# Splitting every weight tile on GpSimd in pieces of 256 columns

## The chip, the cores and the metric

The kernel runs on one core of one Trainium2 chip. The metric is device microseconds of one execution, and the number that stands for a kernel is the median of its runs. One execution is also profiled, and every row of this document is from such a profile. Engines are called as the profile calls them: PE (TensorE matmuls), PEld (its weight loads), DVE (VectorE), ACT (ScalarE), POOL (GpSimd) and SP (SyncE, which only issues DMAs here).

## The reference, cut to what matters

Two small transformer stacks run one after the other on 512 latent tokens and 256 context tokens, with a model width of 1024 in float32. The first has a mixer with a chunk MLP and differential attention ("even"), a windowed attention with sinks ("odd"), and a SwiGLU feed-forward behind each; the second has a gated linear recurrence ("hg") and a latent attention ("mla").

```python
def swiglu(h, w_in, w_out):
    g, u = jnp.split(h @ w_in, 2, axis=-1)
    return (jax.nn.silu(g) * u) @ w_out
...
    for l in range(DEPTH):
...
        h = h + g1 * y
        h = h + g2 * swiglu(modulate(h, norm2_g[l], sh2, sc2), ffn_w_in[l], ffn_w_out[l])
        if need_ctx:
            hc = hc + cg1 * yc
            hc = hc + cg2 * swiglu(modulate(hc, norm2_g[l], csh2, csc2), ffn_w_in[l], ffn_w_out[l])
    return rmsnorm(h, final_g)
```

What matters for the change is that every one of these products `h @ w` is large, in float32, and has its own weights, which come from memory once.

## The kernel before

**A product in three.** A float32 matmul is made of three matmuls in the rounded type fp32r. Each operand is written as high + low, where high is the value rounded to fp32r and low the rest, and the sum high·high + high·low + low·high is accumulated in PSUM. The activations' two parts come from ACT (high: a copy, L1557) and DVE (low: a subtraction, L2111, done by `out_low`). The weights' two parts come from POOL: that is `split` (L497 to L503), which multiplies a tile by ones into a tile of the rounded type (high, L500), drains, and subtracts the high tile from the original into the place of the original (low, L502). A weight tile has 128 partitions and 1024 columns.

**The streams.** SP loads the weights of a stage in the order of their use into a ring of four slots, `ringA` (five slots, `ringB`, for the stages even and hg), as soon as PE has released a slot (`readA`). POOL waits for the tile's landing, splits it, and increments `splitA`; PE waits for that count, multiplies, and releases the slot with its last matmul of it. The high parts lie in the ring that the stage doesn't load (`ringB_r` for a stage of ringA, so slot s of one goes with slot s of the other).

**The stages** run in the order of `ORDER`: even, even_out, ffn_in0, ffn_out0, odd, odd_out, ffn_in1, ffn_out1, hg, hg_out, mla_low, mla, mla_out. Layer 0 has 768 token columns, layer 1's feed-forward and the last product have 512. In hg the weights are split by ACT and DVE, so POOL rests there; in mla POOL splits one gate tile of four for each head (`split_gates`, L521 and L523).

**The feed-forward's input rounds** (`ffn_in`): eleven rounds a layer, each of four tiles. The first two tiles (a gate and an up tile) are taken together, contraction block by contraction block, so PE needs both splits at the start of the pair, and releases both slots only at its end. The third and fourth tile follow one after the other. **The output products** (`out_product`, L701): two halves of four output blocks; in the second half the last four contraction blocks, two slots, are kept for the end and are taken output block by output block, so that the last slot is needed six matmuls after that tail begins. In ffn_out1 and mla_out the width is 512, a half has twelve and eight tiles, and one tile stands against two of DVE's L2111.

Each engine runs its own written-out order and only semaphores join them; nothing is scheduled by a planner.

Of the kernel before, what the change touches and what calls it, by code (L numbers as in the profile page):

```python
# [6 lines left out]
F32 = mybir.dt.float32  # L7
# [3 lines left out]
ALU = mybir.AluOpType  # L11
# [3 lines left out]
P = 128  # L15
D = 1024
DC = D // P
LAT, CTX = 512, 256
# [71 lines left out]
def build(nc, streamA, streamB, streamC, x_in, ctx2_in, smalls_in, consts_in, lvl_in, sgu_in, out):  # L90
    with ExitStack() as ctx:
# [5 lines left out]
        def sem(name):  # L97
            if name not in sems:
                sems[name] = ctx.enter_context(nc.semaphore(name))
            return sems[name]  # L100
# [35 lines left out]
        def C(name):  # L136
            return consts[:, CONST[name][0]:CONST[name][1]]
# [4 lines left out]
        ident, ones = C("ident"), C("ones")  # L142
# [29 lines left out]
        def readA_after(name, g, k):  # L172
            return RA + START_A[name] + g * COUNT[name][1] + k + 1

        def mla_landed(h, e):

            return 16 * (START_A["mla"] // RA + 1) + (h - e) * 8
# [8 lines left out]
        def gate_high(e):  # L186

            return x_r[:, 4 * e:4 * e + 4, LAT:T]
# [5 lines left out]
        def readB_after(name, g, k):  # L194
            return RB + START_B[name] + g * RB + k + 1

        def landedA_at(name, g, k):
            return 16 * ((START_A[name] + k) // RA + 1) + g * (16 * COUNT[name][1] // RA)
# [7 lines left out]
        def landedB_at(name, g):  # L206
            return 16 * (START_B[name] // RB + 1) + g * 16
# [108 lines left out]
        def high_slot(name, s):  # L316

            return (s + 3) % RA if name == "mla_out" else s
# [175 lines left out]
        @block.gpsimd  # L494
        def _(pool):

            def split(ring, ring_r, slot, high_r, high_slot, done):  # L497

                high = high_r[:, high_slot, :]
                nc.gpsimd.tensor_tensor(high, ring[:, slot, :], ones[:, 0:1].broadcast_to([P, D]), ALU.mult)  # L500
                pool.drain()
                nc.gpsimd.tensor_tensor(ring_r[:, slot, :], ring[:, slot, :], high.bitcast(F32), ALU.subtract) \  # L502
                    .then_inc(sem(done), 1)  # L503

            def split_A(name):
                with pool.Fori(0, COUNT[name][0]) as g:
                    for k in range(COUNT[name][1]):
                        s = k % RA
                        pool.wait_ge(landedA[s], landedA_at(name, g, k))
                        if name == "mla_out" and k == 1:  # L510
                            pool.wait_ge(sem("source_ready"), 6)
                        split(ringA, ringA_r, s, ringB_r, high_slot(name, s), "splitA")

            def split_gates():

                pool.wait_ge(readA, readA_after("mla_low", 0, 3))
                with pool.Fori(0, HEADS // 2) as g:
                    for e in range(2):
                        pool.wait_ge(landedA[2 * e + 1], mla_landed(g * 2 + e, e))
                        tile, low = (r[:, 2 * e + 1, :].rearrange("p (a b) -> p a b", b=CTX) for r in (ringA, ringA_r))  # L520
                        nc.gpsimd.tensor_tensor(gate_high(e), tile, ones[:, 0:1].unsqueeze(1).broadcast_to([P, 4, CTX]), ALU.mult)  # L521
                        pool.drain()
                        nc.gpsimd.tensor_tensor(low, tile, gate_high(e).bitcast(F32), ALU.subtract).then_inc(sem("splitA"), 1)  # L523

            def split_B(name):
                with pool.Fori(0, COUNT[name][0]) as g:
                    for s in range(RB):
                        pool.wait_ge(landedB[s], landedB_at(name, g))

                        pool.wait_ge(readB, readB_after(name, g, s - (RB - RH if s < RB - RH else RH)))  # L530
                        split(ringB, ringB_r, s, ringA_r, s % RH, "splitB")

            pool.wait_ge(sem("consts_in"), 16)
            split_B("even")
            pool.wait_ge(sem("ev_exp"), 48)
            split_A("even_out")
            split_A("ffn_in0")
            split_A("ffn_out0")
            split_A("odd")
            pool.wait_ge(sem("od_p"), 60)  # L540
            split_A("odd_out")
            split_A("ffn_in1")
            split_A("ffn_out1")
            pool.wait_ge(sem("hg_o"), HEADS)
            split_A("hg_out")
            split_A("mla_low")
            split_gates()
            pool.wait_ge(sem("ml_pl"), 8 * HEADS)
            split_A("mla_out")
# [2310 lines left out]
```

## Time and profile before

| | us |
|---|---|
| median of the 3 runs | 3603.28 (3601.2 to 3607.29) |
| the profiled execution | 3601.43 |
| its span, first to last instruction | 3599.6 |
| PE busy in it | 3338.3 (93%) |
| DVE busy | 1917.3 (53%) |
| ACT busy | 1167.4 (32%) |
| POOL busy | 1049.6 (29%) |

The profiled execution lies 1.85 us under the median. The busy shares are means over thirteen stages with different limits: POOL has nothing to do for the 1021 us of hg, and more than half of the time to do in the feed-forward of layer 1. A row of a timeline gives the start in us from the span's beginning, the duration, the engine, the line, and the tiles as out<-in; in brackets is the idle time of the engine before it, and what ended it.

### The profile page before, as it was taken

How to read it: one execution, taken by the hardware profiler on the slowest of the kernel's cores; microseconds unless marked ns; L12 is line 12 of the kernel's file. 1: busy time of each engine (PE TensorE's matmuls, PEld its weight loads, DVE VectorE, ACT ScalarE, POOL GpSimd, SP SyncE). 2: the span in 40 equal slices, each digit the busy share in tenths (PEclk: the TensorE clock that was granted, in tenths of full speed). 3: DMA queues.
4: the chain of work that ended last, by engine and by line, in shares of the span. 5: the costliest groups of instructions: out<-in, count | busy, mean ns of one | idle time of the engine just before them, and what ended most of it. 6: DMA issues, size and time to landing. Idle time of an engine off the chain costs nothing.

```text
span 3599.6 us, 54095 instructions
## 1 busy us (share of the span) xinstructions
PE 3338.3 (93%) x21476; PEld 2766.1 (77%) x21476; DVE 1917.3 (53%) x2937; ACT 1167.4 (32%) x1881; POOL 1049.6 (29%) x476
## 2 busy tenths in 40 slices
PE   6998899999998879999999999999997897999988
PEld 4776788888886657777788888888886786777766
DVE  4455520002336654025757878787878443565656
ACT  3443221111223532101244343434342222455542
POOL 2331544545533036678600000000000541111125
PEclk9999999999999989999999999999997987999999
DMA  6222223333211024444311111111112111111112
GB/s 252 85 80 106 102 97 115 118 121 130 82 53 36 13 77 170 163 165 170 106 65 51 52 51 52 50 46 45 43 41 94 42 65 47 36 41 41 35 59 82
DMA packets 83007, 294.69 MB, mean 82 GB/s; under 512 B 8208, under 2 KB 10256, under 8 KB 81936
## 3 DMA queue, kind: packets, MB, share of 16 engines
q1 hardware_dynamic: 76096, 274.30, 21.8%
q10 hardware_dynamic: 6736, 17.83, 1.3%
q8 instruction: 138, 2.26, 0.3%
q14 instruction: 37, 0.30, 0.0%
HBM read 275.32 MB, written 16.78 MB: 81 GB/s over the span
## 4 chain that ended last, share of the span: by engine, by line
PE 33%; DVE 13%; DVEq 4%; issue 1%; ACT 1%; ACTq 0%
PE ps L568 10%; PE ps L701 7%; PE ps L1236 5%; DVE arena L2416 3%; DVE arena L2412 2%; DVEq L2407 2%; DVE rstd L2422 2%; DVE arena L2406 2%; PE ps L1279 2%; DVE arena L2403 1%; PE ps L1304 1%; PE ps L1160 1%; PE ps L1323 1%; PE ps L1150 1%; DVEq L2460 1%
## 5 line engine op out<-in xcount | busy, mean ns | idle before, releaser
L500 POOL TENSOR_TENSOR ringB_r<-ringA,consts 128x1024 fp32r<-128x1024 f32 x200 | 403.5, 2017 | 1900.5 <-PE ps L1160 1021.3
L568 PE MATMUL ps<-x_r,ringB_r 128*128 128x512 f32 (+1 forms) x2616 | 732.2, 349 | 14.0 <-DVE a_r L1999 14.0
L568 PE MATMUL ps<-x_r,ringA_r 128*128 128x512 f32 (+1 forms) x2616 | 740.7, 353 | 3.4 <-DVE rstd L2422 2.5
L502 POOL TENSOR_TENSOR ringA_r<-ringA,ringB_r 128x1024 fp32r<-128x1024 f32 x200 | 493.8, 2469 | 28.9 <-issue 0.7
L568 PEld LDWEIGHTS ps<-x_r,ringB_r 128*128 128x128 f32 x2616 | 415.4, 189 | 90.5 <-issue 24.2
L568 PEld LDWEIGHTS ps<-x_r,ringA_r 128*128 128x128 f32 x2616 | 414.2, 189 | 73.7 <-DVE rstd L2422 6.0
L701 PE MATMUL ps<-a_r,ringB_r 128*128 128x512 f32 (+1 forms) x1440 | 362.5, 360 | 21.9 <-DVE a_r L2111 11.6
L568 PE MATMUL ps<-a_r,ringA_r 128*128 128x512 f32 x1472 | 378.1, 338 | 0.0
L2186 DVE TENSOR_TENSOR arena<-arena,ps 128x768 f32 (+1 forms) x44 | 36.1, 821 | 585.4 <-PE ps L568 371.7
L568 PE MATMUL ps<-a_r,ringB_r 128*128 128x512 f32 (+1 forms) x1144 | 345.5, 357 | 0.0
L701 PEld LDWEIGHTS ps<-a_r,ringB_r 128*128 128x128 f32 x1440 | 240.0, 191 | 66.4 <-DVE a_r L2111 21.5
L2111 DVE TENSOR_TENSOR a_r<-arena,a_r 128x768 fp32r<-128x768 f32 (+1 forms) x120 | 175.3, 1500 | 185.1 <-ACT a_r L1557 185.1
L568 PEld LDWEIGHTS ps<-a_r,ringA_r 128*128 128x128 f32 x1472 | 224.7, 188 | 32.8
L701 PE MATMUL ps<-a_r,ringA_r 128*128 128x512 f32 x720 | 219.0, 358 | 0.0
L568 PEld LDWEIGHTS ps<-a_r,ringB_r 128*128 128x128 f32 x1144 | 189.6, 190 | 30.1
L701 PE MATMUL ps<-arena_r,ringB_r 128*128 128x512 f32 (+1 forms) x768 | 195.8, 364 | 7.8 <-DVE arena_r L2111 7.8
L1557 ACT ACTIVATE a_r<-arena 128x768 fp32r<-128x768 f32 (+1 forms) x120 | 82.8, 731 | 286.6 <-PE ps L701 281.3
L1236 PE MATMUL ps<-arena_r 128*128 128x256 f32 (+1 forms) x768 | 147.7, 319 | 9.2 <-DVE arena_r L2559 6.8
L701 PEld LDWEIGHTS ps<-arena_r,ringB_r 128*128 128x128 f32 x768 | 129.1, 192 | 33.4 <-issue 9.0
L2111 DVE TENSOR_TENSOR arena_r<-arena,arena_r 128x768 fp32r<-128x768 f32 (+1 forms) x64 | 89.6, 1428 | 108.5 <-ACT arena_r L1557 108.5
L521 POOL TENSOR_TENSOR x_r<-ringA,consts 128x1024 fp32r<-128x1024 f32 x16 | 30.3, 1893 | 376.1 <-DMA ringA<-streamA 376.1
L1236 PEld LDWEIGHTS ps<-arena_r 128*128 128x128 f32 x768 | 123.4, 194 | 20.0 <-issue 7.6
(360 smaller groups left out, 5600.0 us busy)
## 6 DMA issues: line engine op xcount, KB each, us to landing
ringA<-streamA SPq DMA_DIRECT2D x232, 512.0 KB, 3.5
arena<-streamC SPq DMA_DIRECT2D x136, 512.0 KB, 6.9
ringB<-streamB SPq DMA_DIRECT2D x100, 512.0 KB, 3.5
x_scratch<-x ACTq DMA_DIRECT2D x8, 1024.0 KB, 6.6
x<-x_in SPq DMA_DIRECT2D x2, 3072.0 KB, 12.2
x<-x_scratch SPq DMA_DIRECT2D x3, 2048.0 KB, 8.7
a<-streamC SPq DMA_DIRECT2D x8, 512.0 KB, 12.6
x_scratch<-x ACTq DMA_DIRECT2D x2, 1536.0 KB, 7.8
```

The source lines that it names most:

```text
L500: nc.gpsimd.tensor_tensor(high, ring[:, slot, :], ones[:, 0:1].broadcast_to([P, D]), ALU.mult)
L502: nc.gpsimd.tensor_tensor(ring_r[:, slot, :], ring[:, slot, :], high.bitcast(F32), ALU.subtract) \
L568: mm = nc.tensor.matmul(ps[:, bank + half, 0:tn], wk, src[:, k, t], start=k == 0 and i == 0, stop=k == DC - 1 and i == 2)
L701: mm = nc.tensor.matmul(ps[:, 2 * n + half, 0:tn], w, src[:, t], start=k == 0 and i == 0, stop=k == nk - 1 and i == 2)
L1236: mm = nc.tensor.matmul(out, w, src, start=start and i == 0, stop=stop and i == 2, skip_group_check=True)
L1279: mm = nc.tensor.matmul(ps[:, 7, :], w, src[:, k, 0:LAT], start=k == 0 and i == 0, stop=k == DC - 1 and i == 2)
L1557: nc.scalar.activation(out_ring(name, p, chunk.shape[-1])[0], chunk, ACT.Copy).then_inc(sem("out_high"), 1)
L2111: TT(low, chunk, high.bitcast(F32), ALU.subtract).then_inc(sem("out_low"), 1)
L2406: TT(halves(H["ql"][:, p, :], h), halves(B["q"], h), P_queries, ALU.mult).then_inc(sem("hg_lvl"), 1)
L2407: dve.drain()
L2412: TT(S_keys, S_keys, both_ways(P_, 0, T + 2 * h - 1, h, True), ALU.mult)
L2416: TT(P_queries, P_queries, both_ways(P_, h, T - 1, h, True), ALU.mult)
```

## The change

Both instructions of a split become four, over 256 columns each: first the four multiplications, then the drain, then the four subtractions, of which the last one increments the semaphore. The gate tiles of mla are cut in the same way. No wait, no count and no buffer is changed, and PE, DVE, ACT and SP execute the same instructions in the same order as before.

```diff
-            def split(ring, ring_r, slot, high_r, high_slot, done):
-
-                high = high_r[:, high_slot, :]
-                nc.gpsimd.tensor_tensor(high, ring[:, slot, :], ones[:, 0:1].broadcast_to([P, D]), ALU.mult)
+            def split(ring, ring_r, slot, high_r, high_slot, done, n=D // 4):
+
+                parts = [slice(at, at + n) for at in range(0, D, n)]
+                for t in parts:
+                    nc.gpsimd.tensor_tensor(high_r[:, high_slot, t], ring[:, slot, t], ones[:, 0:1].broadcast_to([P, n]), ALU.mult)
                 pool.drain()
-                nc.gpsimd.tensor_tensor(ring_r[:, slot, :], ring[:, slot, :], high.bitcast(F32), ALU.subtract) \
-                    .then_inc(sem(done), 1)
+                for t in parts:
+                    last = nc.gpsimd.tensor_tensor(ring_r[:, slot, t], ring[:, slot, t], high_r[:, high_slot, t].bitcast(F32),
+                                                   ALU.subtract)
+                last.then_inc(sem(done), 1)
...
-                        nc.gpsimd.tensor_tensor(gate_high(e), tile, ones[:, 0:1].unsqueeze(1).broadcast_to([P, 4, CTX]), ALU.mult)
+                        for i in range(4):
+                            nc.gpsimd.tensor_tensor(gate_high(e)[:, i, :], tile[:, i, :], ones[:, 0:1].broadcast_to([P, CTX]), ALU.mult)
                         pool.drain()
-                        nc.gpsimd.tensor_tensor(low, tile, gate_high(e).bitcast(F32), ALU.subtract).then_inc(sem("splitA"), 1)
+                        for i in range(4):
+                            last = nc.gpsimd.tensor_tensor(low[:, i, :], tile[:, i, :], gate_high(e)[:, i, :].bitcast(F32), ALU.subtract)
+                        last.then_inc(sem("splitA"), 1)
```

POOL's rows for the first two tiles of a round of ffn_in1, before the change (the branch is the head of the loop, ringB_r the high part, ringA_r the low one; the waits on `landedA0` and `landedA1` are those for the tiles' landing):

```order
L506 UNCONDITIONAL_BRANCH
L506 ISA
L500 TENSOR_TENSOR ringB_r<-ringA,consts 128x1024 [waits landedA0]
L502 TENSOR_TENSOR ringA_r<-ringA,ringB_r 128x1024
L500 TENSOR_TENSOR ringB_r<-ringA,consts 128x1024 [waits landedA1]
L502 TENSOR_TENSOR ringA_r<-ringA,ringB_r 128x1024
```

The same two tiles with the change:

```order
L509 UNCONDITIONAL_BRANCH
L509 ISA
L501 TENSOR_TENSOR ringB_r<-ringA,consts 128x256 [waits landedA0]
L501 TENSOR_TENSOR ringB_r<-ringA,consts 128x256 x3
L504 TENSOR_TENSOR ringA_r<-ringA,ringB_r 128x256 x4
L501 TENSOR_TENSOR ringB_r<-ringA,consts 128x256 [waits landedA1]
L501 TENSOR_TENSOR ringB_r<-ringA,consts 128x256 x3
L504 TENSOR_TENSOR ringA_r<-ringA,ringB_r 128x256 x4
```

Four instructions have become sixteen, in the same place, behind the same waits; the loops of all other stages change alike, and ffn_out1 and mla_out run the same rows with more tiles to a loop.

## Rows read from the trace of the kernel before

**Rows 1.** The page, busy time of the engines: us (share of the span) xinstructions.

```profile
PE 3338.3 (93%) x21476; PEld 2766.1 (77%) x21476; DVE 1917.3 (53%) x2937; ACT 1167.4 (32%) x1881; POOL 1049.6 (29%) x476
```

**Rows 2.** Timeline of POOL in ffn_in1, two tiles with no DVE work beside them.

```profile
1476.90 1.89 POOL L500 TENSOR_TENSOR ringB_r<-ringA,consts 128x1024 fp32r<-128x1024 f32 x1 [6.64 <-DMA ringA<-streamA]
1478.93 2.39 POOL L502 TENSOR_TENSOR ringA_r<-ringA,ringB_r 128x1024 fp32r<-128x1024 f32 x1
1481.28 1.90 POOL L500 TENSOR_TENSOR ringB_r<-ringA,consts 128x1024 fp32r<-128x1024 f32 x1
1483.32 2.39 POOL L502 TENSOR_TENSOR ringA_r<-ringA,ringB_r 128x1024 fp32r<-128x1024 f32 x1
```

**Rows 3.** Timeline of POOL in ffn_out1.

```profile
1699.33 2.66 POOL L502 TENSOR_TENSOR ringA_r<-ringA,ringB_r 128x1024 fp32r<-128x1024 f32 x1
1701.95 2.34 POOL L500 TENSOR_TENSOR ringB_r<-ringA,consts 128x1024 fp32r<-128x1024 f32 x1
1704.44 2.66 POOL L502 TENSOR_TENSOR ringA_r<-ringA,ringB_r 128x1024 fp32r<-128x1024 f32 x1
```

**Rows 4.** Timeline of DVE in the same stretch of ffn_out1.

```profile
1700.93 1.61 DVE L2111 TENSOR_TENSOR a_r<-arena,a_r 128x512 fp32r<-128x512 f32 x1 [1.20 <-ACT a_r L1557]
...
1702.46 2.38 DVE L2111 TENSOR_TENSOR a_r<-arena,a_r 128x512 fp32r<-128x512 f32 x1
```

**Rows 5.** Timeline of PE in ffn_in1, where a round's pair begins.

```profile
1485.23 0.39 PE L568 MATMUL ps<-a_r,ringB_r 128*128 128x512 f32 x1
1485.45 0.39 PE L568 MATMUL ps<-x_r,ringA_r 128*128 128x512 f32 x1
1485.76 0.50 PE L568 MATMUL ps<-x_r,ringB_r 128*128 128x512 f32 x1
```

**Rows 6.** Timeline of POOL in ffn_out1, first and last tile of 24.

```profile
1652.01 1.89 POOL L500 TENSOR_TENSOR ringB_r<-ringA,consts 128x1024 fp32r<-128x1024 f32 x1 [10.65 <-DMA ringA<-streamA]
...
1776.53 2.40 POOL L502 TENSOR_TENSOR ringA_r<-ringA,ringB_r 128x1024 fp32r<-128x1024 f32 x1
```

**Rows 7.** The chain that ended last, end of ffn_out1: start us, us, what.

```profile
1782.77 9.12 PE ps L701 x39
1791.89 1.68 PE ps L635 x16
1793.57 0.80 PE ps L701 x3
```

**Rows 8.** Timeline of POOL in mla_out, second and last tile of 16.

```profile
3486.61 1.89 POOL L500 TENSOR_TENSOR ringB_r<-ringA,consts 128x1024 fp32r<-128x1024 f32 x1 [2.23 <-DVEq L2622]
...
3565.16 2.40 POOL L502 TENSOR_TENSOR ringA_r<-ringA,ringB_r 128x1024 fp32r<-128x1024 f32 x1
```

**Rows 9.** Timeline of PE in mla_out, near its end.

```profile
3571.62 0.73 PE L701 MATMUL ps<-arena_r,ringB_r 128*128 128x512 f32 x2
```

**Rows 10.** PE's waits in four stretches: even_out, odd, odd_out, ffn_out1 (total, times, longest).

```profile
PE ps L701 <- DVEq L2302: 5.3, 1, 5.3
...
PE ps L1019 <- DVE arena L2332: 6.1, 1, 6.1
PE ps L1019 <- ACT arena L1661: 5.7, 1, 5.7
...
PE ps L1042 <- DVE arena L2354: 6.3, 3, 3.3
...
PE ps L701 <- DVE a_r L2111: 8.8, 4, 4.8
```

**Rows 11.** DVE's groups at the starts of even_out, odd, odd_out, mla: busy us, mean ns.

```profile
L2111 DVE TENSOR_TENSOR a_r<-arena,a_r 128x768 fp32r<-128x768 f32 x4 | 11.2, 2868 | 0.0
...
L2332 DVE TENSOR_TENSOR arena<-arena 128x512 f32<-128x512 f32 x2 | 4.4, 2224 | 0.1
L2344 DVE TENSOR_TENSOR st<-smalls,st 128x2 f32<-128x2 f32 x1 | 2.3, 2305 | 0.0
...
L2354 DVE TENSOR_SCALAR arena<-arena,st 128x640 f32<-128x640 f32 x2 | 5.0, 2508 | 0.2
...
L2555 DVE TENSOR_TENSOR arena<-arena,ringB 128x512 f32<-128x512 f32 x1 | 2.3, 2319 | 0.4 <-issue 0.4
```

## The prediction

> **What bounds the kernel now.** I read the page first: PE is busy for 93% of the span [rows 1], so a gain can only come from the 7% in which it waits, and a loss comes from whatever makes it wait more. PE's waits say for whom: no row of them names POOL, and the long ones in even_out, odd, odd_out and ffn_out1 name DVE, or ACT behind DVE [rows 10]. So I looked at what DVE does in those stretches, and found instructions that are far too long for their size: a subtraction over 2 columns takes 2305 ns, one over 512 columns 2224 [rows 11]. All of them run while POOL splits weights.
>
> The two timelines of ffn_out1 show why. A DVE instruction starts at 1700.93 and ends at 1702.54, which is 0.55 us after POOL's subtraction has ended (1699.33 + 2.66 = 1701.99). POOL's next record, from 1701.95, ends at 1704.29, which is 1.75 us after DVE has ended. DVE's next one ends at 1704.84, again 0.55 us after POOL, and POOL's next at 1707.10, 2.26 us after DVE [rows 3, 4]. The two engines take turns, one whole instruction at a time: POOL holds DVE up for 1.75 or 2.26 us, DVE holds POOL up for 0.55. A tile then takes 1.75 + 0.55 + 2.26 + 0.55 = 5.11 us, and so it is: 1704.44 - 1699.33 [rows 3]. Without DVE it takes 1481.28 - 1476.90 = 4.38 [rows 2].
>
> The second thing to see is where POOL itself is close to the path though no wait names it. In ffn_in1 POOL waits 6.64 us for a tile of the pair, splits both back to back and ends at 1483.32 + 2.39 = 1485.71 [rows 2]; PE's first matmul on the pair's second tile starts at 1485.76, 0.31 us after the one before, where the usual step is 0.22 [rows 5]. The pair's slots are released only at its end, so release, landing, two splits and pair form a loop without slack, once a round. In ffn_out1 a contended tile takes 5.11 us, and PE's end hangs on the last tile as well: split at 1776.53 + 2.40 = 1778.93 [rows 6], first used at 1782.77 [rows 7], 3.8 us later. In mla_out it is split at 3567.56 [rows 8] and used at 3571.62 [rows 9].
>
> **The change, part by part.** *What a cut costs.* Each tile gets six instructions more and the same columns. No row shows a split of 256 columns, so the price of a cut, c, is bounded. From below it is nothing, if the next piece's start hides wholly behind the one before; against that speaks that a subtraction which needs 2.26 us once DVE is out of the way is followed by the next start after 1481.28 - 1478.93 = 2.35 [rows 2, 3], so 0.09 is seen even back to back. From above I take 0.28: from a multiplication's start to its subtraction's start 2.03 us pass, though it needs 1.75 [rows 2, 3], and this turn holds a drain, which a cut doesn't. Between them lies 0.14, the record of 2.39 to 2.40 less 2.26 [rows 2, 3]: what an instruction spends before its data flow. I take 0.14, since a piece has to start like any other instruction and the 0.09 counts an overlap with the end of a long predecessor. A tile then costs 6 x 0.14 = 0.84 us more: 5.22 alone, 5.95 beside DVE.
>
> The Trainium skill (Perfetto Trace Analysis, GPSIMD Engine Instruction) says that a GpSimd record's length is unreliable, and that instructions should be timed from start to start. By that reading c is the 0.09 of the rows and the sum below comes out at about no change. I keep 0.14, since the turns in rows 3 and 4 fix the ends of the records to some hundredths.
>
> *ffn_in1.* Ten of the eleven rounds close the loop (the first pair is loaded during odd_out). Both splits of the pair lie in it: 10 x 2 x 0.84 = +16.8 us. The third and fourth tile, and all of ffn_in0 (768 token columns, so PE takes half as long again for a tile), have cover: the two tiles of PE that run while the pair is reloaded are longer there by more than the 1.7 us that the pair's splits gain.
>
> *ffn_out1.* 24 tiles at 5.95 us from 1652.01 [rows 6] end at 1794.8, and then PE needs its last 9.12 + 1.68 + 0.80 = 11.6 us [rows 7]: 1806.4 against 1794.4 now, +12.0 us. The 8.8 us that PE waits there for L2111 [rows 10] don't come off this, because the wait goes over to POOL: L2111 will be early, and the split late.
>
> *mla_out.* Fifteen tiles at 5.95 from 3486.61 end at 3575.9 [rows 8]; the last is used at 3571.62 [rows 9]: +4.2 us.
>
> *What the cuts give back.* A DVE instruction that has to wait now waits for a piece, 0.44 or 0.57 us and at most 0.71 with its start, so about 0.6, and then needs its 0.55. In even_out four L2111 of 768 columns fall from 2868 ns [rows 11] to some 1.45 us, 5.7 us in all, and PE's wait of 5.3 on that chain [rows 10] should go. In odd the two L2332, and the two like instructions ahead of them, fall from 2224 ns to 1.2 us: 4 x 1.04 = 4.2 of the 6.1 us; the 2-column L2344 falls from 2.3 to 0.8 us, 1.5 off the 5.7 [rows 10, 11]. In odd_out two L2354 fall from 2508 ns to 1.2, 2.6 us, and I allow 1.9 for the small ones between them, together 4.5 of the 6.3 us and the short waits around it [rows 10, 11]. At the starts of hg_out, mla and mla_out one or two such instructions stand before PE, like L2555 at 2319 ns [rows 11]: 2.7 us for the three. Sum: 5.3 + 5.7 + 4.5 + 2.7 = -18.2 us. These prefetches have four tiles of lead, so that POOL's own 0.84 a tile costs nothing there.
>
> *No cost elsewhere.* even, ffn_out0, hg_out and mla give POOL pauses longer than 0.84 us between tiles; hg has no POOL work.
>
> **Sum.** 16.8 + 12.0 + 4.2 - 18.2 = +14.8 us on the profiled execution's 3601.43: 3616 us. Its median was 1.85 us higher, so against the 3603.28 shown this is +0.35%. About 0.2%, 7 us, is what a measurement of this kernel can tell from no change.
>
> **The rivals.** *Cheap cuts: faster.* The sum turns on c alone. With c = 0.05 a tile beside DVE takes 5.41: ffn_in1 costs 6.0, ffn_out1 ends its last split at 1781.8, before PE asks, and then some 4 of the 8.8 us of waits for L2111 come back; mla_out costs nothing: 6.0 - 4 - 18.2 = -16, 3585 us; with c = 0, 3577. The point from which it decides is c of about 0.07. For it speaks that records overlap: the next starts at 1481.28, before the last has ended (1478.93 + 2.39 = 1481.32) [rows 2]; against it the 0.09 that is seen all the same. *Balance.* With c = 0.10, 5.71 a tile: 12.0 + 6.3 + 0.6 - 18.2 = +0.7, 3602 us. *Dear cuts.* With c = 0.28, 6.79 a tile: ffn_in1 33.6, ffn_out1's last split at 1815, +32, mla_out 3588.5, +16.8: +64, 3666 us. For it speaks that 1.75 us of a multiplication may hold a fixed part that a quarter of the columns pays too; no row separates it. The Trainium skill (GPSIMD Engine Reference, Elementwise — side-by-side cycle accounting) gives 4497 ns for the two-input instruction over 2048 columns: with the 2.39 us of 1024 here this leaves 0.3 us that don't shrink with the columns, and would make this the likely case; no run here shows that figure. *No relief.* If POOL's pieces kept DVE out until the last, the change would not do what it does for DVE and only the costs stay: +33, 3634 us. Against it: DVE got its turn at 1701.99 although POOL's next record had already begun at 1701.95, with no drain between [rows 3, 4].
>
> **How the numbers follow.** The forecast (c from 0.12 to 0.2, 3609 to 3638 us) gets 0.40, balance 0.20, cheap cuts 0.27, dear cuts 0.10, no relief 0.03. So faster by over 0.2% has 0.27, within 0.2% 0.20, slower 0.40 + 0.10 + 0.03 = 0.53. The range goes from 3586 (c of 0.05, most of the cheap case) to 3648 (c of 0.23), and leaves out the dear end and the cheapest: less than 2 in 10. Both signs are in it; the forecast's own range is the 3609 to 3638 above.
>
> **What would show it.** Right, if in the profile after: a tile without DVE beside it takes 5.1 to 5.4 us from start to start of its first piece; rounds of ffn_in1 last 1.7 us longer, with PE idle before the pair's second tile; POOL has no idle time between its tiles of ffn_out1, where L2111 falls below 1.3 us; and PE's waits of 5.3 and 6.1 us in even_out and odd fall below 2. Wrong, if pieces follow each other faster than 0.53 us (multiplication) and 0.65 (subtraction), or if DVE's long instructions keep their 2.2 us.

## The result, and the profile after

The change takes 3618.73 us (median of 6 runs, 3617.37 to 3620.23) against 3604.47 us before (6 runs, 3601.2 to 3607.29): a ratio of 1.0045, 95% interval 1.0034 to 1.0056. The kernel has become 0.45% slower, some 14 to 16 us; forecast were +14.8 and 3616 (the 3616 is counted from the profiled execution, 1.85 us under the median of then; from that median the same sum gives 3618). The profiled span is 3616.2 us, 16.6 more than before.

The page of the changed kernel: busy time of the engines, the chain that ended last by engine and by line, and three of the costliest groups.

```profile
PE 3345.3 (93%) x21476; PEld 2760.8 (76%) x21476; DVE 1785.1 (49%) x2937; ACT 1167.3 (32%) x1881; POOL 1302.4 (36%) x1892
...
PE 62%; DVE 13%; POOL 12%; issue 4%; DVEq 4%; ACT 2%; POOLq 2%; DMA 1%; SPq 0%; ACTq 0%
...
L501 POOL TENSOR_TENSOR ringB_r<-ringA,consts 128x256 fp32r<-128x256 f32 x800 | 512.8, 671 | 1707.7 <-PE ps L1166 1019.6
...
L504 POOL TENSOR_TENSOR ringA_r<-ringA,ringB_r 128x256 fp32r<-128x256 f32 x800 | 602.1, 784 | 28.8 <-issue 0.7
...
L2117 DVE TENSOR_TENSOR a_r<-arena,a_r 128x768 fp32r<-128x768 f32 (+1 forms) x120 | 118.7, 1024 | 259.7 <-ACT a_r L1563 259.6
```

Against [rows 1] POOL is busy for 253 us more and DVE for 132 us less, with the same DVE instructions: DVE no longer stands waiting inside them. POOL is now 12% of the chain that ended last.

PE's waits show both sides. First a stretch with ffn_in1, then ffn_out1, then mla_out, then the starts of even_out and odd (all of the changed kernel; total, times, longest):

```profile
PE ps L574 <- POOL ringA_r L504: 16.3, 10, 2.5
...
PE ps L707 <- POOL ringA_r L504: 18.4, 15, 4.5
...
PE ps L707 <- POOL ringA_r L504: 7.1, 7, 4.4
...
PE ps L916 <- ACT sq L1642: 0.9, 1, 0.9
...
PE ps L1025 <- ACT arena L1667: 3.9, 1, 3.9
...
PE ps L1025 <- DVE arena L2338: 1.2, 1, 1.2
```

The waits for DVE of [rows 10] are gone or short (5.3 in even_out to nothing, 6.1 in odd to 1.2). New waits for POOL stand in the three stages where the prediction put the cost.

DVE's groups at the start of odd, with the change (busy us, mean ns): the first has both of its inputs in SBUF and had 2224 ns in [rows 11], the second reads one of them from PSUM.

```profile
L2338 DVE TENSOR_TENSOR arena<-arena 128x512 f32<-128x512 f32 x2 | 2.1, 1065 | 0.1
...
L2335 DVE TENSOR_TENSOR arena<-ps,consts 128x512 f32<-128x512 f32 x2 | 1.4, 685 | 13.7 <-PE ps L931 13.7
```

POOL's timeline in ffn_in1, two tiles with no DVE beside them (x4 is four pieces in a row), and in ffn_out1, one tile with two of DVE's L2117 beside its multiplications:

```profile
1483.03 2.33 POOL L501 TENSOR_TENSOR ringB_r<-ringA,consts 128x256 fp32r<-128x256 f32 x4 [5.34 <-DMA ringA<-streamA]
1485.50 2.83 POOL L504 TENSOR_TENSOR ringA_r<-ringA,ringB_r 128x256 fp32r<-128x256 f32 x4
1488.28 2.33 POOL L501 TENSOR_TENSOR ringB_r<-ringA,consts 128x256 fp32r<-128x256 f32 x4
...
1716.60 3.23 POOL L501 TENSOR_TENSOR ringB_r<-ringA,consts 128x256 fp32r<-128x256 f32 x4
1719.97 2.82 POOL L504 TENSOR_TENSOR ringA_r<-ringA,ringB_r 128x256 fp32r<-128x256 f32 x4
1722.75 3.22 POOL L501 TENSOR_TENSOR ringB_r<-ringA,consts 128x256 fp32r<-128x256 f32 x4
```

Alone a tile takes 1488.28 - 1483.03 = 5.25 us from start to start, 0.87 more than the 4.38 of [rows 2]: 0.145 us for each of six cuts. Beside DVE it takes 1722.75 - 1716.60 = 6.15, where the prediction had 5.95.

**Stage by stage.** PE executes the same instructions in the same order in all kernels, so a stage's length can be read as the time between the same two PE instructions in each timeline (ffn_in1: 1385.29 to 1657.54 before, 1359.51 to 1649.47 with the change). "Before" is three profiles of the unchanged kernel, the one shown and the two repeats below; "ffn_out1" reaches to hg's first recurrence, "odd" includes the norm ahead of it.

| stage, us | before | with the change | difference | forecast |
|---|---|---|---|---|
| even_out | 104.1 to 105.3 | 93.7 | -10.4 to -11.6 | -5.3 |
| ffn_out0 | 184.6 to 186.5 | 189.6 | +3.1 to +5.0 | 0 |
| odd and odd_out | 339.9 to 342.8 | 319.9 | -19.9 to -22.8 | -10.2 |
| ffn_in1 | 272.3 to 272.8 | 290.0 | +17.2 to +17.7 | +16.8 |
| ffn_out1 | 211.6 to 212.5 | 231.2 | +18.7 to +19.6 | +12.0 |
| hg_out | 152.8 to 153.0 | 150.6 | -2.2 to -2.4 | } -2.7 with |
| mla_low, mla | 531.4 to 531.5 | 527.4 | -4.0 to -4.1 | } mla_out's start |
| mla_out | 110.5 | 122.5 | +12.0 | +4.2 |

So the sum was right and its parts were not: the three costs come to 48 to 49 us where 33 were forecast, and the gains to 37 to 41 where 18.2 were.

### The profile page after: what moved, and what is told of

Its sections match the earlier page's. It is cut to its first block, busy times and chain, and to the rows that moved or that the text cites. A ratio compares the mean times of both kernels' runs of the same rounds, so it can differ in the third digit from the quotient of the medians.

```text
span 3616.2 us, 55511 instructions
## 1 busy us (share of the span) xinstructions
PE 3345.3 (93%) x21476; PEld 2760.8 (76%) x21476; DVE 1785.1 (49%) x2937; ACT 1167.3 (32%) x1881; POOL 1302.4 (36%) x1892
## 3 DMA queue, kind: packets, MB, share of 16 engines
q8 instruction: 138, 2.26, 0.3%
## 4 chain that ended last, share of the span: by engine, by line
PE 62%; DVE 13%; POOL 12%; issue 4%; DVEq 4%; ACT 2%; POOLq 2%; DMA 1%; SPq 0%; ACTq 0%
PE ps L574 25%; PE ps L707 11%; POOL ringB_r L501 6%; POOL ringA_r L504 6%; PE ps L1242 5%; DVE arena L2422 2%; POOLq L502 2%; DVE arena L2418 2%; DVEq L2413 2%; DVE rstd L2428 2%; DVE arena L2412 2%; PE ps L1285 2%; PE ps L683 1%; PE ps L946 1%; DVE arena L2409 1%
## 5 line engine op out<-in xcount | busy, mean ns | idle before, releaser
L501 POOL TENSOR_TENSOR ringB_r<-ringA,consts 128x256 fp32r<-128x256 f32 x800 | 512.8, 671 | 1707.7 <-PE ps L1166 1019.6
L504 POOL TENSOR_TENSOR ringA_r<-ringA,ringB_r 128x256 fp32r<-128x256 f32 x800 | 602.1, 784 | 28.8 <-issue 0.7
L574 PEld LDWEIGHTS ps<-a_r,ringA_r 128*128 128x128 f32 x1472 | 224.5, 188 | 32.9
L2117 DVE TENSOR_TENSOR a_r<-arena,a_r 128x768 fp32r<-128x768 f32 (+1 forms) x120 | 118.7, 1024 | 259.7 <-ACT a_r L1563 259.6
L525 POOL TENSOR_TENSOR x_r<-ringA,consts 128x256 fp32r<-128x256 f32 x64 | 38.2, 629 | 353.6 <-DMA ringA<-streamA 353.6
L707 PEld LDWEIGHTS ps<-a_r,ringA_r 128*128 128x128 f32 x720 | 121.4, 192 | 22.3
```

The source lines that it names most:

```text
L501: nc.gpsimd.tensor_tensor(high_r[:, high_slot, t], ring[:, slot, t], ones[:, 0:1].broadcast_to([P, n]), ALU.mult)
L504: last = nc.gpsimd.tensor_tensor(ring_r[:, slot, t], ring[:, slot, t], high_r[:, high_slot, t].bitcast(F32), ALU.subtract)
L574: mm = nc.tensor.matmul(ps[:, bank + half, 0:tn], wk, src[:, k, t], start=k == 0 and i == 0, stop=k == DC - 1 and i == 2)
L707: mm = nc.tensor.matmul(ps[:, 2 * n + half, 0:tn], w, src[:, t], start=k == 0 and i == 0, stop=k == nk - 1 and i == 2)
L2117: TT(low, chunk, high.bitcast(F32), ALU.subtract).then_inc(sem("out_low"), 1)
```

## The experiments

The theory: the costs come from POOL's longer tile in three stages where PE is close behind POOL, the gains from DVE's instructions that no longer wait for a whole one of POOL's. The rivals: that pieces cost wherever they are, or that the price of a cut isn't one per instruction. In most kernels the pieces' size is set by stage, with this edit:

```diff
-            def split(ring, ring_r, slot, high_r, high_slot, done, n=D // 4):
+            def split(ring, ring_r, slot, high_r, high_slot, done, n):
...
-                        split(ringA, ringA_r, s, ringB_r, high_slot(name, s), "splitA")
+                        split(ringA, ringA_r, s, ringB_r, high_slot(name, s), "splitA", PIECE.get(name, 256))
```

**Gains alone, costs alone.** The first kernel keeps the pieces out of the long loops, the second has them only there (whole gate tiles in mla too, and 1024 where PIECE says nothing):

```diff
+            PIECE = {"even": 1024, "ffn_in0": 1024, "ffn_out0": 1024, "ffn_in1": 1024, "ffn_out1": 1024, "mla_out": 1024}
```
```diff
+            PIECE = {"ffn_in1": 256, "ffn_out1": 256, "mla_out": 256}
```

> Pieces of 256 in even_out, odd, odd_out, hg_out, mla_low and mla; whole tiles in even, both feed-forwards and mla_out. Theory (the price lies in the loops where POOL is close to PE, the gain where DVE works beside prefetches): only the gains remain. By the shifts of PE's instructions between the two traces they are -32 us up to the first token columns of ffn_in1 (without the +0.8 of even and the +5.4 of ffn_out0) and -6 us from hg_out to the start of mla_out, together -38: about 3566 us. By the sizes of the prediction -18: 3586. Rival (the price is paid wherever there are pieces, the gain comes with shorter pieces in the long loops too): 3600 or more. In ffn_out0 six matmuls should take 1.04 us again if the pieces set PE's pace there, and 1.06 as with the change if not.

> Pieces of 256 in ffn_in1, ffn_out1 and mla_out alone, whole tiles in all other stages. By the shifts in the two traces: +17.8 in ffn_in1, +18.8 in ffn_out1, +12 in mla_out, so about +48: 3652 us. By the sizes of the prediction (16.8 + 12.0 + 4.2) +33: 3637. Rival (part of the loss is an after-effect of the earlier stages, such as transfers that come earlier): under 3630.

Measured: 3574.56 us for the gains alone (ratio 0.9913, 0.9898 to 0.9927; about -31 us), 3644.92 for the costs alone (1.0115, 1.0098 to 1.0131; +39 to +41, by the medians and by the ratio). Both have the sign, and most of the size, 31 of 38 and some 40 of 48 us. In the first, ffn_in1 takes 273.2 us, ffn_out1 213.2 and mla_out 110.6, as before the change; in the second 288.8, 228.3 and 121.4, 1 to 3 us less than with it. The first falls 7 us short of the shifts in two places: odd_out takes 61.6 us (59.2 to 62.1 before, 55.8 with the change), and mla_low with mla 530.8 and not 527.4. In the second odd_out has whole tiles and takes 56.2. So the gain of odd_out belongs to the first tiles of ffn_in1, which POOL splits while odd_out's DVE work runs. Its size is less sure: the next kernel has odd_out in pieces and ffn_in1 whole, as the first has, and takes 58.1 us there. With first tiles in pieces of 256 or 128 odd_out takes 55.1 to 56.6 us in four kernels, with whole ones 58.1 to 62.1 in five profiles.

**The loop of ffn_in1.** The change with `PIECE = {"ffn_in1": 1024}`.

> The change, but whole tiles in ffn_in1. Theory (loop of release, landing, two splits, pair): the ten waits of PE on POOL, 16 us, go, and the rounds are as short as before: about 17 to 18 us under the change, 3601 us. Rival (the loop has slack, and the longer rounds come from PE or DMA): within 4 us of the change, 3615 or more.

Measured: 3601.12 us (0.9991, 0.9980 to 1.0001). No wait of PE for POOL is left in ffn_in1, and it takes 273.0 us. The loop without slack is what cost the 17 us there.

**The price of a cut.** Two pieces of 512 everywhere (the gate tiles too), and eight of 128 in ffn_in1 alone:

```diff
+                        split(ringA, ringA_r, s, ringB_r, high_slot(name, s), "splitA", PIECE.get(name, 512))
```
```diff
+            PIECE = {"ffn_in1": 128}
```

> Two pieces of 512 everywhere, so two cuts a tile instead of six. Theory (price per cut 0.145 us): a tile alone 4.38 + 0.29 = 4.67 us from start to start, ffn_in1 +5.8 us, ffn_out1 about +4, mla_out +2 to +4; the gains fall to some 60 percent of 38, -23: about -10, 3594 us. Rival (the price is for being cut at all, a step, as if each instruction but the first of a row paid a part of its own): a tile alone 5.0 us or more, ffn_in1 +13 or more, and a time above 3600.

> Eight pieces of 128 columns in ffn_in1 alone, whole tiles in all other stages: the price of a cut in a loop without slack, and nothing else. Theory (each instruction more costs 0.145 us, however short it is): 14 cuts a tile, 4.38 + 2.03 = 6.41 us from start to start of a tile alone, 20 tiles on the loop, +40.6 us in ffn_in1: about 3643 us. Rival 1 (the price is a share that falls with the size of the piece, as if starts overlapped): a tile of 5.6 us or less, +25 or less. Rival 2 (short pieces have a least duration of some 0.5 us): a tile of 8 us, +72.

Measured: 3593.01 us with halves (0.9964, 0.9951 to 0.9977), ffn_in1 278.2 us, 5.4 to 5.9 over before; 3658.44 us with eighths (1.0150, 1.0134 to 1.0167). POOL's timelines in ffn_in1, first with halves, then with eighths:

```profile
1441.67 2.04 POOL L503 TENSOR_TENSOR ringB_r<-ringA,consts 128x512 fp32r<-128x512 f32 x2 [5.58 <-DMA ringA<-streamA]
...
1446.35 2.03 POOL L503 TENSOR_TENSOR ringB_r<-ringA,consts 128x512 fp32r<-128x512 f32 x2
```
```profile
1586.13 2.91 POOL L503 TENSOR_TENSOR ringB_r<-ringA,consts 128x128 fp32r<-128x128 f32 x8 [4.66 <-DMA ringA<-streamA]
1589.18 3.40 POOL L506 TENSOR_TENSOR ringA_r<-ringA,ringB_r 128x128 fp32r<-128x128 f32 x8
1592.54 2.92 POOL L503 TENSOR_TENSOR ringB_r<-ringA,consts 128x128 fp32r<-128x128 f32 x8
```

A tile takes 4.68 us with 2 cuts, 5.25 with 6 and 6.41 with 14: 0.15, 0.145 and 0.145 us a cut over the 4.38. The price is one per instruction, down to pieces of 128 columns; a single price for being cut at all, and a share that falls with the size of the piece, are out.

But eighths made ffn_in1 60 us longer (332.8), not 40.6. PE's waits there, and its timeline where one of them ends:

```profile
PE ps L573 <- POOL ringA_r L506: 39.6, 10, 5.2
```
```profile
1599.01 0.79 PE L573 MATMUL ps<-x_r,ringB_r 128*128 128x512 f32 x1 [4.08 <-POOL ringA_r L506]
1599.60 0.63 PE L573 MATMUL ps<-a_r,ringB_r 128*128 128x512 f32 x1
1600.03 0.63 PE L573 MATMUL ps<-x_r,ringA_r 128*128 128x512 f32 x1
...
1603.87 0.59 PE L573 MATMUL ps<-x_r,ringA_r 128*128 128x512 f32 x1
1604.30 0.40 PE L573 MATMUL ps<-x_r,ringB_r 128*128 128x512 f32 x1
1604.53 0.40 PE L573 MATMUL ps<-a_r,ringB_r 128*128 128x512 f32 x1
```

The waits are the 40 us of the theory. After this wait of 4.08 us eleven matmuls, from 1599.60 to 1604.30, take 0.43 us from start to start instead of 0.23, the lower of TensorE's two levels (1.2 instead of 2.4 GHz): 11 x 0.20 = 2.2 us, and ten such rounds make about 20. The granted clock is 0.92 in this ffn_in1 (1386 to 1716). In the changed kernel's, with waits of at most 2.5 us, it is 1.00 (1360 to 1648).

**Which instruction holds DVE up.** The change with only the subtractions cut, and with only the multiplications cut (the gate tiles alike):

```diff
-                for t in parts:
-                    nc.gpsimd.tensor_tensor(high_r[:, high_slot, t], ring[:, slot, t], ones[:, 0:1].broadcast_to([P, n]), ALU.mult)
+                nc.gpsimd.tensor_tensor(high_r[:, high_slot, :], ring[:, slot, :], ones[:, 0:1].broadcast_to([P, D]), ALU.mult)
```
```diff
-                for t in parts:
-                    last = nc.gpsimd.tensor_tensor(ring_r[:, slot, t], ring[:, slot, t], high_r[:, high_slot, t].bitcast(F32),
-                                                   ALU.subtract)
+                last = nc.gpsimd.tensor_tensor(ring_r[:, slot, :], ring[:, slot, :], high_r[:, high_slot, :].bitcast(F32), ALU.subtract)
```

> The change, but only the subtractions are cut; each multiplication is one instruction again. Theory: three cuts a tile, 0.44 us: ffn_in1 +8.8, ffn_out1 about +9, mla_out about +6. POOL's longest hold is 1.75 us instead of 2.26, and only half of the instructions are long, so half of the gains of 38 stay, -19: about +5, 3609 us. Rival (relief is all or nothing, since a chain of DVE meets a long instruction in every tile): gains under 8, 3620 us.

> The change, but only the multiplications are cut; each subtraction is one instruction again, so POOL's longest hold stays 2.26 us. Theory: the same costs as with cut subtractions, +24, but a third of the gains, -13: about +11, 3615 us, and slower than with cut subtractions by some 6 us. Rival (the drain between the halves or the count of instructions matters, not the longest hold): the two within 2 us of each other.

Measured: 3590.14 us with cut subtractions (0.9967, 0.9955 to 0.9979), 3604.83 with cut multiplications (1.0005, 0.9996 to 1.0015). The order is the theory's, and the distance is 15 us, not 6, so the rival (the two within 2 us) is out; ffn_in1 costs the forecast 9 in both (281.4 and 281.6). Both times came out lower than expected, the first by 19 us. About half of that is smaller costs: ffn_out1 takes 217.4 and 218.8 us, 5 to 7 over before and not 9, and mla_out 110.8 and 113.4, 0.3 and 2.9 over before and not 6. The other half is larger gains. I had scaled them by the number of long instructions, but a chain of DVE gains where a long one actually meets it: even_out takes 94.0 and 92.6 us, nearly all of its gain or more, odd with odd_out 325.3 and 335.0. DVE's groups at the start of odd, with cut multiplications:

```profile
L2333 DVE TENSOR_TENSOR arena<-arena,consts 128x512 f32<-128x512 f32 x2 | 3.8, 1905 | 0.0
L2347 DVE TENSOR_TENSOR st<-smalls,st 128x2 f32<-128x2 f32 x1 | 2.3, 2327 | 0.0
...
L2332 DVE TENSOR_TENSOR arena<-ps,consts 128x512 f32<-128x512 f32 x2 | 1.4, 684 | 14.4 <-PE ps L928 14.4
```

The instruction over 2 columns takes 2.33 us again, as in [rows 11]: it met a whole subtraction, whose 2.26 us the prediction had.

**Pieces where POOL runs ahead.** As the first kernel, but the first four tiles of ffn_in1 and the first three of mla_out, split beside the end of the stage ahead, are cut too (the first iteration of POOL's loop is written out for it):

```diff
+            CUT_FIRST = {"ffn_in1": 4, "mla_out": 3}
...
+                        split_tile(name, g, k, 256 if k < CUT_FIRST[name] else PIECE[name])
```

> As the kernel in which the long loops have whole tiles (3574.6 us), but with pieces of 256 also in the first four tiles of ffn_in1, split beside odd_out's end, and the first three of mla_out, split beside the end of mla. Theory (pieces pay where POOL runs ahead and DVE stands before PE): odd_out gets back the 5.8 us by which it is longer there than with the change, and the end of mla some 1.5: about 3567 us. Rival (the difference in odd_out is no matter of pieces): 3574 again.

Measured: 3569.46 us (0.9905, 0.9889 to 0.9920), the best time here, about 34 us under the kernel before. The interval overlaps that of the first kernel, so the step between these two is seen by stage alone: odd_out 56.6 us instead of 61.6 (of which some 3.5 may be no matter of these pieces, by the 58.1 above), mla_low and mla 527.4 instead of 530.8, ffn_in1 273.7 and mla_out 110.7 as before the change.

**The kernel before, profiled again**, twice, with no edit.

> The kernel before, unchanged, profiled again: what the readings by stage are worth. In ffn_out0 the profile of before has PE at 1.04 us for six matmuls, the change and seven of the eight experiments at 1.06 for most or all of the stage or part of it, among them kernels that differ from the kernel before only in later stages. Theory (the step is one that PE falls into, whatever POOL does): 1.06, or both, in at least one of two repeats, so ffn_out0 is up to 5 us longer than in the first profile. Rival (pieces in any stage set it): 1.04 in both. All other stages should stand within 2 us of the first profile.

> The same kernel once more, for the second of the two repeats, with the same expectation.

Measured: 3601.89 and 3606.22 us, beside 3602.67 for the same kernel. Between the same two instructions even_out and ffn_out0 differ by 1 to 2 us, odd_out by 2.6 to 2.9 (a little outside the 2 expected); the table above carries this. The stretch from 870 to 1000 us, which lies in ffn_out0 and holds no wait of PE, in the first repeat, with the change, and with eighths in ffn_in1 alone (window, us, busy time and instructions of PE, PEld, DVE, ACT, POOL, granted clock, DMA share, GB/s):

```profile
870.00:1000.00 130.00, 130.00 (x752) 113.68 (x751) 45.00 (x42) 26.83 (x35) 78.60 (x36) 1.00 0.24 77
```
```profile
870.00:1000.00 130.00, 130.00 (x738) 112.66 (x737) 40.77 (x43) 27.04 (x35) 94.17 (x133) 1.00 0.23 77
```
```profile
870.00:1000.00 130.00, 130.00 (x738) 112.72 (x737) 45.04 (x42) 27.62 (x35) 77.24 (x35) 1.00 0.23 77
```

752 matmuls or 738 in the same 130 us at the same granted clock. The third kernel executes the same as the kernel before up to there, with whole tiles, and still has 738. So the pieces do not set this step, and the rival falls. The theory is half borne out: both repeats have 752 here and fall into the slower step, 1.06 us for six matmuls instead of 1.04, only near the stage's end, behind one matmul that comes 0.1 us late (1029.97 to 1031.03 in the first). All three profiles of the kernel before have 752, and every other kernel was profiled once, so it isn't excluded that the step belongs to the program as built. The 1.8 us by which both repeats are longer in ffn_out0 than the first profile are something else: 1.6 of them lie in the first 66 matmuls (13.1 us instead of 11.5), where the granted clock was 0.88 (859 to 873 of the first repeat) and 1.00 in the first profile (861 to 873), behind the same waits of 1.60 and 2.27 us. With the change it was 0.88 there too (850 to 864).

## Why the prediction was right, and where it was not

**The total was right by luck, because two errors cancelled.** The mechanism stands: POOL and DVE take turns by whole instructions, so shorter pieces relieve DVE and lengthen POOL's tile, and the places are those named. The sizes of both sides were too small: costs 48 instead of 33, gains about 39 instead of 18.2, and another 3 to 5 us are ffn_out0, forecast at nothing.

*What a cut costs.* Right: 0.145 us against the 0.14 chosen, 5.25 us for a tile alone against 5.22. The Trainium skill (GPSIMD Engine Reference, Elementwise — side-by-side cycle accounting) would have had some 0.3 us, an estimate from its 4497 ns for 2048 columns; cuts measured in three sizes give half of that. The rival of dear cuts is out, and so are cheap cuts and balance, which needed 0.05 and 0.10. The reading of the Trainium skill (Perfetto Trace Analysis, GPSIMD Engine Instruction), from start to start, is the one that gives 0.145 here; the 0.09 was what the rows showed behind a long instruction, and less than a cut costs.

*ffn_in1.* Right: +17.2 to +17.7 against +16.8, gone with whole tiles, 5.4 to 5.9 with two cuts and 9 with three. ffn_in0, forecast at nothing, takes 402.3 us against 402.3 to 403.4 before.

*ffn_out1.* The step that failed is "24 tiles at 5.95". A tile beside DVE takes 6.15: each of DVE's two L2117 costs POOL (3.22 - 2.33) / 2 = 0.445 us, so 5.25 + 0.89 = 6.14, while I had added the cuts to a contended tile in which the two turns took 5.11 - 4.38 = 0.73. The first tile starts at 1644.02 and the last ends at 1791.67, 147.65 us later instead of 24 x 5.95 = 142.8: 4.9 of the missing 6.7 us. PE then starts with 10.74 us for the 39 matmuls that took 9.12 in [rows 7]:

```profile
1785.58 3.18 POOL ringB_r L501 x4
1789.59 2.09 POOL ringA_r L504 x3
1791.82 10.74 PE ps L707 x39
```

This is the chain that ended last, with the change; it had waited for 4.46 us, and matmuls behind that go at the lower level (1793.35 to 1793.78, 0.43 us), which is another 1.6. That the wait for L2111 "goes over to POOL" was right for most of it: PE waits 18.4 us for POOL there and 2.3 for L2117, where it had waited 8.8 for L2111.

*mla_out.* The same two errors, +12.0 instead of +4.2. The second tile starts at 3491.85 and the last ends at 3585.31: 93.46 us instead of 15 x 5.95 = 89.25, 4.2 more than forecast. Then PE's timeline with the change:

```profile
3585.46 1.19 PE L707 MATMUL ps<-arena_r,ringB_r 128*128 128x512 f32 x2 [4.45 <-POOL ringA_r L504]
3586.45 0.63 PE L707 MATMUL ps<-arena_r,ringA_r 128*128 128x512 f32 x1
3586.88 1.05 PE L707 MATMUL ps<-arena_r,ringB_r 128*128 128x512 f32 x2
...
3591.55 0.40 PE L707 MATMUL ps<-arena_r,ringA_r 128*128 128x512 f32 x1
3591.78 0.40 PE L707 MATMUL ps<-arena_r,ringB_r 128*128 128x512 f32 x1
```

From 3585.46 to 3591.55 fourteen matmuls take 6.1 us where 14 x 0.23 = 3.2 would do: +2.9. The rest, 0.7, is that POOL's second tile starts later against PE than before.

*What the cuts give back.* The two waits named in the signs went as forecast, 5.3 to nothing and 6.1 to 1.2. The step that failed is to price a wait at its own length, and to count too few of the waits. The start of even_out, us 366 to 379 of the first repeat of the kernel before, and us 365 to 379 with the change (the granted clock is the third number from the end):

```profile
366.00:379.00 13.00, 7.73 (x23) 5.70 (x22) 12.74 (x6) 0.24 (x1) 8.88 (x4) 0.65 0.00 0
```
```profile
365.00:379.00 14.00, 14.00 (x79) 11.99 (x78) 6.93 (x3) 1.95 (x3) 13.57 (x22) 1.00 0.00 1
```

Before, the wait of 5.3 us is followed by matmuls at the lower level; six of them take 375.25 - 373.19 = 2.06 us in that repeat, where the same six take 1.04 in most of ffn_out0. With the change PE never stops long there and the granted clock stays at 1.00. A wait of 2.0 us for ACT shortly ahead of it is gone as well. At odd's start the granted clock was 0.65 over 1086 to 1104 of the profile before, at odd's end 0.56 over 1304 to 1326; with the change it is 0.89 and 0.79 over the same work (1081 to 1092 and 1289 to 1304). Over odd and odd_out together PE is idle 13.5 to 15.9 us less than before, where 10.2 were forecast, and busy 6.5 to 7.0 us less with the same matmuls, at a mean granted clock of 0.95 instead of 0.90. In even_out it is idle 6.9 us less, where 5.3 were forecast, and busy 3.5 to 4.8 less, at 0.94 instead of 0.90.

*"No cost elsewhere".* Right for ffn_out0 too as far as the runs tell: it takes 189.6 us with the change and 189.6 with eighths in ffn_in1 alone, whose tiles are whole there. Of the 3 to 5 us over before about 3 are PE's step (11.66 us instead of 11.44 in 13 of the stage's 16 stretches of 66 matmuls), and most of the rest, against the first profile, is the lower clock at the stage's start. hg_out and mla, named there, gained.

*The turns.* L2338 over 512 columns falls from the 2224 ns of [rows 11] to 1065, as forecast (1.2 us), and its neighbour that reads PSUM (L2335 with the change, L2332 above) takes 685 ns with the change and 684 beside whole subtractions: it is not held. The Trainium skill (SBUF — State Buffer, SBUF: two separate sides) states this as a lock that GpSimd and a VectorE instruction with two SBUF inputs hold for a whole instruction; the traces agree (1065 and 2224 ns for the one, 685 and 684 for the other).

What stays open: what puts PE into the slower step in ffn_out0, why the clock fell at that stage's start in some profiles, and how much of the 14 us the two make up in the timed runs (3 to 5 in the profiles). That DVE's turn costs POOL 0.445 us with pieces and (5.11 - 4.38) / 2 = 0.365 without is measured, not explained.

## What to carry to other kernels

An instruction that takes turns with another engine's should be cut where its own engine runs ahead and the other one stands before the bottleneck, and left whole where its own engine is the one waited for: here the same cut is worth about -34 us in the right places and some +40 in the wrong ones. Price a cut by a measured duration per instruction (0.145 us on GpSimd), and a wait of TensorE by its length and by what the lower clock adds behind it, where the rows show that it fell. When a forecast sum agrees with the measured one, compare the terms: these were off by 15 and 20 us.

## What the runs showed of the hardware that was not expected

After waits of 4.08 to 5.3 us PE's matmuls went at half their rate for some 4 to 6 us (0.43 instead of 0.23 us each with 512 columns); in ffn_in1 of the changed kernel, with waits up to 2.5 us, the granted clock stayed at 1.00. The length of the wait alone doesn't decide it: in ffn_out1 of that kernel the granted clock is 0.76 behind a wait of 2.75 us (1663 to 1670) and 1.00 behind one of 2.48 (1749 to 1756), and at the start of ffn_out0 the same waits of 1.60 and 2.27 us were followed by 1.00 in one profile of the kernel before and by 0.88 in another. And PE has two steps at the same granted clock for the same work in ffn_out0, 1.04 and 1.06 us for six matmuls, which a profile of the unchanged kernel can mix (1.06 only near the stage's end).
